# VectorE's copies in the odd layer's projection reordered, and the tail of an attention tile issued four units earlier

**Profile.** How to read it: one execution, slowest core, us unless ns; L and a number is a source line. 1 busy time by engine, 2 the same in 40 slices (tenths; PEclk the granted TensorE clock), 3 DMA queues, 4 the chain that set the end, 5 groups by cost and what they waited for, 6 DMA issues and landing times.

```text
span 1517.7 us, 38874 instructions
## 1 busy us (share of the span) xinstructions
PE 1323.1 (87%) x16856; PEld 920.5 (61%) x16856; DVE 520.7 (34%) x1144; ACT 337.8 (22%) x671; POOL 164.5 (11%) x238
## 2 busy tenths in 40 slices
PE   5988899989999998999877659998899889998872
PEld 2447764458888656898544424455574678964441
DVE  1333452234446755111111043567555421111103
ACT  2222211133333113000000022453452300000001
POOL 2003320013433001000000012010000010000001
PEclk8998899999999998999999959998879899999996
DMA  9857426431111143899999973144314479999995
GB/s 397 314 188 238 152 92 234 154 118 53 59 59 59 58 169 149 329 395 398 385 396 399 427 310 124 56 173 176 116 52 167 177 259 339 397 388 398 390 421 187
DMA packets 42105, 354.68 MB, mean 234 GB/s; under 512 B 5707, under 2 KB 10651, under 8 KB 23664
## 3 DMA queue, kind: packets, MB, share of 16 engines
q1 hardware_dynamic: 21456, 302.11, 50.8%
q0 software_dynamic: 8704, 28.53, 5.5%
q10 hardware_dynamic: 11808, 22.03, 4.5%
HBM read 321.63 MB, written 31.01 MB: 232 GB/s over the span
## 4 chain that ended last, share of the span: by engine, by line
PE 68%; DMA 15%; issue 7%; DVE 6%; ACT 3%; POOL 0%; SPq 0%; ACTq 0%; POOLq 0%; DVEq 0%
PE PB L688 63%; DMA arena<-in_w_moe 7%; PE PB L691 5%; DMA ring<-in_w_moe 4%; DVE arena L2011 2%; DMA ring<-in_w_mod 2%; ACT arena L1540 1%; DMA dispatched<-arena,rows_i 1%; DMA expert_out<-arena 1%; DMA arena<-dispatched 1%; DVE arena L2015 0%; DVE small L2024 0%; DMA arena<-expert_out,rows_i 0%; DVE x L2011 0%; DVE arena L2018 0%
## 5 line engine op out<-in xcount | busy, mean ns | idle before, releaser
L688 PE MATMUL PB<-arena 64*64 64x64 f32 (+6 forms) x9756 | 500.7, 298 | 53.4 <-DMA arena<-in_w_moe 30.7
L688 PEld LDWEIGHTS PB<-arena 64*64 64x64 f32 (+3 forms) x9756 | 406.9, 131 | 142.1 <-issue 81.7
L688 PE MATMUL PB<-ring,hT 128*128 128x512 f32 (+1 forms) x720 | 314.4, 592 | 7.7 <-DVE hT L2014 3.6
L688 PEld LDWEIGHTS PB<-ring,hT 128*128 128x128 f32 x720 | 137.5, 194 | 168.4 <-issue 163.1
L688 PE MATMUL PB<-ring,arena 128*32 128x256 f32 (+2 forms) x3456 | 200.4, 387 | 26.8 <-DMA ring<-in_w_moe 23.8
L688 PEld LDWEIGHTS PB<-ring,arena 128*32 128x32 f32 x3456 | 150.5, 112 | 68.5 <-issue 22.4
L1540 ACT ACTIVATE arena<-PB 128x256 f32<-128x256 f32 (+3 forms) x217 | 106.4, 490 | 340.2 <-PE PB L688 288.6
L691 PE MATMUL PB<-cst,arena 128*128 128x128 f32 (+2 forms) x758 | 114.5, 290 | 42.2 <-ACT arena L1540 19.2
L691 PEld LDWEIGHTS PB<-cst,arena 128*128 128x128 f32 (+2 forms) x758 | 87.5, 152 | 88.0 <-issue 54.7
L2432 DVE TENSOR_TENSOR arena<-arena,PB 128x256 f32<-128x256 f32 (+1 forms) x32 | 15.1, 471 | 312.1 <-PE PB L688 298.8
L542 POOL TENSOR_TENSOR arena<-arena,cst 128x256 f32<-128x256 f32 x72 | 49.0, 696 | 279.8 <-DVE arena L2011 248.0
(11 more groups left out here) (149 smaller groups left out, 931.6 us busy)
## 6 DMA issues: line engine op xcount, KB each, us to landing
arena<-in_w_moe SPq DMA_DIRECT2D x50, 2048.0 KB, 17.1
ring<-in_w_moe SPq DMA_DIRECT2D x46, 2048.0 KB, 16.2
ring<-in_w_mod SPq DMA_DIRECT2D x24, 2048.0 KB, 9.1
ring<-in_w_mix SPq DMA_DIRECT2D x22, 2048.0 KB, 8.3
dispatched<-gate ACTq DMA_DIRECT2D x1, 8320.0 KB, 41.3
arena<-dispatched POOLq DMA_DIRECT2D x20, 256.0 KB, 9.1
expert_out<-gate ACTq DMA_DIRECT2D x1, 3456.0 KB, 15.6
expert_out<-arena ACTq DMA_DIRECT2D x12, 288.0 KB, 9.4
```

The source lines that it names most:

```text
L688: return nc.tensor.matmul(out, lhsT, rhs, start=start, stop=stop, **k)
```

**Timings so far.**

| stretch, us | what runs | TensorE busy, us | VectorE busy, us | ScalarE busy, us | granted clock |
|---|---|---|---|---|---|
| 984 to 1010 | blocks 8 to 11 of the projection | 26.00 | 17.99 | 13.63 | 1.00 |
| 1010 to 1038 | pairs, attention of tile 0 | 23.42 | 20.54 | 11.02 | 1.00 |
| 1038 to 1065 | tile 1, units 16 to 21 | 23.23 | 15.45 | 9.61 | 0.75 |
| 1065 to 1078 | tile 1, units 22 to 24 | 9.70 | 6.30 | 6.53 | 0.85 |
| 1078 to 1109 | tile 1 and the start of tile 2 | 30.30 | 18.21 | 15.77 | 0.95 |
| 1109 to 1119 | tile 2, units 38 and 39 | 7.17 | 4.56 | 6.89 | 0.63 |
| 1119 to 1135 | tile 2, to its end | 15.84 | 9.32 | 7.13 | 0.70 |

**Reference program.**

```python
def odd_project(h, w_in, q_norm_g, w_q_up, kv_norm_g, mla_qn_g, diff_qn_g, diff_kn_g):
    cq, ckv, krope, qd, kd, vd = split_cols(h @ w_in, ODD_SPLITS)
    q_c = rms_norm(to_heads(rms_norm(cq, q_norm_g) @ w_q_up, H_C), mla_qn_g)
    ckv = rms_norm(ckv, kv_norm_g)
    q_d = rms_norm(qd..., diff_qn_g)
    k_d = rms_norm(kd..., diff_kn_g)
...
def odd_attend(q_c, k_c, v_c, q_d, k_d, v_d, lam_p, lam_init, subln_g, w_out):
    o_c = blocked_attention(q_c[:, :, None], k_c[:, :, None], v_c, (NOPE_C + ROPE_C) ** -0.5)[:, :, 0]
    o_d = blocked_attention(q_d, k_d, v_d, DH_D ** -0.5)
    lam = exp(sum(lp[0] * lp[1])) - exp(sum(lp[2] * lp[3])) + lam_init
    o_d = rms_norm(o_d[:, :, 0] - lam * o_d[:, :, 1], subln_g) * (1.0 - lam_init)
    return jnp.concatenate([from_heads(o_c), from_heads(o_d)], axis=-1) @ w_out
```

**Change tried.** Five places change, all in the odd layer. On VectorE's side of the projection, the copy of block 9 moves ahead of the wait for and the reduction of the squares of the differential queries and keys, and the reciprocal, the pair normalisation of tile 0 and the copy of block 11 move from head item 6 to head item 5. In attention, on all three engines, the squares, root, subnorm and transposes of the tile before move from units 20 to 23 (and 36 to 39) to units 16 to 19 (and 32 to 35).

```diff
@@ tensor, attend
                     if u in PAIRS:
                         tile_pairs(PAIRS[u], 4 + u % 2, 5 - u % 2)
-                    if u in (23, 39):
+                    if u in (19, 35):
                         odd_mixed_T(u // 16 - 1)
@@ scalar
                         if u > 16:
                             weights_T(u - 1)
-                        if u in (21, 37):
+                        if u in (17, 33):
                             root("dd", u // 16 - 1)
@@ vector, odd_prepare
                     if n in (0, 2):
                         oin_copy(n + 5)
                     if n == 4:
+                        oin_copy(9)
                         for t in range(TILES):
                             dve.wait_ge(*when("dsq", t))
                             red(small[:, 80 + 16 * t:96 + 16 * t], h8(sq2[:, t % 2, :], 16), "dsum", t)
                         ts(small[:, 80:128], small[:, 80:128], 1.0 / 64, EPS, ALU.mult, ALU.add, "var", "d")
-                        oin_copy(9)
-                    if n == 6:
+                    if n == 5:
                         dve.wait_ge(*when("root", "d"))
                         step(V.reciprocal(small[:, 80:128], small[:, 80:128]))
                         pair_norm(0)
                         oin_copy(11)
@@ vector, attend
                     if u < 20:
                         pair_norm(2, u - 14)
-                    if u in (20, 36):
+                    if u in (16, 32):
                         squares(u // 16 - 1)
-                    if u in (22, 38):
+                    if u in (17, 33):
                         subnorm(u // 16 - 1)
-                    if u in (23, 39):
+                    if u in (19, 35):
                         mixed(1, u // 16 - 1)
```

**Outcome.** Change in run time: +0.67%.

With the change the kernel takes 1535.56 us (median of 9 runs); the kernel before, over all runs of this comparison, has a median of 1527.22 us (9 runs, 1519.13 to 1533.56). The ratio is 1.0067, with a 95% interval from 1.0040 to 1.0095: slower by some 10 us (the medians differ by 8.3 us). One of the nine executions after the change took 3503.21 us and is not in the ratio; the other eight took 1531.13 to 1546.74 us.

A forecast was written before the change was run, and what follows sets the result against it. TensorE bounds the odd layer's input projection, fed by VectorE and ScalarE in fixed order. Two waits add 11.3 us, attention's gain and the lower clock about cancel, giving 1530.5 us, range 1525 to 1536.

The forecast's parts named there:

- First wait: Odd layer's projection: the copy of block 9 delays the reductions, so TensorE's head product of item 6 waits; about 5.3 us.
- Second wait: Odd layer's projection: sums and norm of item 6 follow block 11's copy, so its transposes wait about 6 us more.
- The clock: After the new stalls: a lower granted clock costs 0 to 4 us.
- Attention: Tile tail four units earlier: moved table loads fall beside other modulation products; 1 to 3 us of gain.
- The way to the other side: Odd layer: both waits shrink as shifted head items arrive in time, attention gains 5 us; 1515 us, chance faster 0.04.

**Why the prediction was right in its mechanism and missed the time's level.**

**The main cause.** The kernel got slower because two PSUM copies of VectorE, of blocks 9 and 11 of the projection, were put ahead of work that TensorE needs sooner, while each copy itself has to wait for a TensorE block. (The head items are the steps between the blocks that multiply, norm and transpose keys and queries; item 6 is the last.) TensorE then waits 5.33 us before the head product of item 6 and 6.11 us before the transposes of item 6, and runs at half clock behind each wait; the projection's end grows by 15.42 us. With the copy of block 9 moved alone the stretch grew by 7.77 us and the kernel by 0.54%; with VectorE's reciprocal, pair normalisation and copy of block 11 moved alone from item 6 to item 5 by 7.68 us and 0.38%; with the copy of block 11 left in place and the rest moved (reciprocal and pair normalisation), by 0.00 us and -0.01% (each against its run of the kernel before).

**First wait: right, but for one link.** The forecast followed block 9's end, its copy, the first reduction, the third square, the last reduction, the root and the copies of head item 5, and said 5.3 us. Measured: 5.33 us, in the changed kernel and with the copy of block 9 moved alone. The three reductions began at 998.30 us, behind the copy, and the copies of item 5 that the head product waits for at 1002.62 us. The forecast had the last reduction wait for the third square. In truth the three reductions ran back to back (3.73 us), with that square over at 1000.67 us, before the second reduction was, and it is by luck that the sum, with 3.54 us for these links, came to nearly the same.

**Second wait: right.** The forecast took the copy of block 11 with the sums and the norm of item 6 behind it and said about 6 us. Measured: 6.11 us, and 6.12 us with that copy, the reciprocal and the pair normalisation moved alone.

**The clock: right in kind, and its size at or over the top of its range.** The forecast allowed 0 to 4 us for a lower granted clock. The 15.42 us are the two waits, 11.44, less the 0.69 us of a wait between the transposes that is gone, and 4.66 us that TensorE was busy longer with the same matmuls. Of these, 2.24 are the head product (4.99 us for 2.75, granted clock 0.56) and 2.09 the 20 transposes (4.66 us for 2.57, granted clock 0.50). The forecast let this term and the gain in attention cancel; the traces have 4.66 against 2.98 us. TensorE had been busy without a gap at 2.4 GHz ahead of each wait, and ran at 1.2 GHz behind it. The Trainium skill says the same in its page "TensorE: Matmul & The Clock Gate", section "What's actually happening": the clock has these two levels, and idleness brings it to the lower one. By that rule the trace agrees.

**Attention: the size right in the changed kernel's trace, its reason only in part.** The forecast gave 1 to 3 us of gain, since ScalarE's table loads would fall beside modulation products (products of TensorE for later stages). The changed kernel's trace gained 2.98 us, all of it in tile 1, the first tile of latent tokens; the ratio of the runs with the moved tail alone, -0.22% (-0.49 to 0.04), doesn't tell it from nothing. The loads weren't hidden there: the matmul behind them began 10.81 us after the scores of units 18 and 19 (a unit is one head or map of one tile), with the tail alone 10.79 us, and 9.17 us before, with no load beside it. The wait before it was 0.46 us where TensorE ran slow on the product ahead of it (3.64 us) and 1.80 us where it ran faster (3.10 us). What went are the waits of 1.93, 0.45 and 0.93 us near unit 22. In tile 2 a wait stayed: root and exponential still need one table load each, 1.28 us apiece, between the exponentials of units 33 and 34, and the first of them waits for VectorE's squares. TensorE waited 2.33 us where it had waited 2.83 us. The Trainium skill gives about 1283 ns for the load itself in "ScalarE: Activation LUTs", section "What ACT_TABLE_LOAD costs", and the trace agrees with its 1.28 us. That section counts about 2.66 us for a whole switch, by which two switches would take, as an estimate, 5.3 us; in the trace with the tail moved alone the next activation began 0.01 us after the load ended (a load from 1095.59 us for 1.28 us, the activation at 1096.88), so a switch took 1.3 us, and the measurement decides.

**The sum: right within its measurement.** Forecast was 1530.5 us for a kernel at 1519.35 us, that is 11.2 us more, or 0.73%. Measured: 0.67% (0.40 to 0.95). The single parts give 0.54 + 0.38 - 0.22 = 0.70%, each known to about 0.3.

**The step that failed is the level.** The forecast put its 11.2 us on 1519.35 us, the median of three runs that lay within 2.1 us, as if that were the time of the kernel before. It isn't that steady: the same kernel had a median of 1527.22 us over 9 runs and 1523.23 us over 35 runs, between 1513.85 and 1533.56 us. The three are among the nine; the other six took 1523.61 to 1533.56 us, with a median of 1528.7. What sets the level of such a group of runs stays open. So the time came out at 1535.56 us, 5.1 us above the forecast, and the forecast of 1530.5 us, read against 1527.22 us, says +3.3 us where +8.3 us was measured. The range of 1525 to 1536 us spent its width on the terms of the change, whose sum the traces put at 12.4 us for the 11.2 forecast, and left out the scatter of the base, whose median alone moved by 7.9 us; the time stayed inside it by 0.4 us, by luck. The stretches without an edit show scatter in the six traces too (both kernels and four with a part of the change): 993.98 to 997.47 us ahead of the change and 380.16 to 384.78 us behind it.

**The way to the other side didn't open.** It had the head items arrive in time all the same, and attention gain 5 us. Item 6 had nearly 4 us to spare before (norm over at 1006.11 us, transposes at 1009.95), and none of that helps when the step ahead of them waits for TensorE's own next block.

**What to carry to other kernels.**

On an engine that runs its program in order, a step that waits for TensorE's current block must stand behind everything that TensorE needs right after that block; moving it ahead turns slack of either side into a loop of waits. Work that waits for nothing may move ahead as far as the slack allows: 3.1 us of normalisation, moved ahead of item 6, cost nothing here. And a forecast of a time needs the spread of the base over many runs beside the size of the change: here the change was forecast to within 1.3 us of the traces, while the median of the base moved by 7.9 us between 3 runs and 9.

**What was not expected of the hardware.**

A wait of 5.33 us or 6.11 us was enough, each of the four times it was seen (twice in the changed kernel, once with each of its two parts alone), for the matmuls behind it to run at about half speed: a head product of 4.99 and 5.01 us for 2.75, and 20 transposes of 4.66 us where 16 had taken 1.91 and 4 had taken 0.66. Between the two waits the clock came back: block 11 ran at 2.4 GHz (1.00). With the slow matmuls the two moved copies cost 7.77 and 7.68 us up to the first scores, 1.46 and 1.25 times the length of their waits. How long the lower clock lasts differed: behind the second wait the first scores ran at full speed in the changed kernel (2.05 us) and at half speed in the kernel with only the reciprocal, pair normalisation and copy of block 11 moved (3.78 us, granted clock 0.50 up to 1028.70 us). In attention, where waits are short and many, the granted clock differed from execution to execution: the stretch from the first scores to unit 18 took 24.20 us at a clock of 1.00 or 0.99 in two traces, and 25.79, 27.55 and 31.80 us at 0.93, 0.88 and 0.72 in three others, with the same recorded operations and no long wait ahead of the slow ones. (The sixth, 26.98 us at 0.87, is the one with the slow first scores.) Some of the 1% scatter of this kernel's times may come from there; no run separates it from the rest.
